# Moving norm products, store buffers, recurrence slots and first weight loads in a fused decoder layer

**Profile.** One profiled execution on the slowest core, in us unless ns is written; L12 is line 12 of the kernel. 1 busy time (PEld: TensorE's weight loads), 2 busy tenths in 40 slices (PEclk: granted clock), 3 DMA queues, 4 the chain that ended last, 5 costly groups with the idle time before them and its releaser, 6 DMA issues.

```text
span 1454.2 us, 25261 instructions; the slowest of 8 cores (1438.0 to 1454.2 us)
## 1 busy us (share of the span) xinstructions
PE 1357.8 (93%) x7718; PEld 722.3 (50%) x7789; DVE 856.2 (59%) x1613; ACT 539.9 (37%) x1263; POOL 379.9 (26%) x512
## 2 busy tenths in 40 slices
PE   4899999899789999999889977999999999999996
PEld 1344444344346566665445433444444555665664
DVE  1444454547468667776855655666676554554656
ACT  3201001568433233435667554333423442103025
POOL 1000010201224344443510343444444220100002
PEclk9899999999899999999999999999999999999998
DMA  8954544376598857575566862775765333635533
GB/s 185 219 83 69 78 69 60 69 164 149 145 184 224 198 110 124 109 144 99 90 149 152 178 146 55 137 145 102 153 129 98 60 68 62 119 63 88 96 72 131
DMA packets 107954, 173.62 MB, mean 119 GB/s; under 512 B 26392, under 2 KB 63280, under 8 KB 107824
## 3 DMA queue, kind: packets, MB, share of 16 engines
q0 software_dynamic: 26784, 86.16, 38.7%
q1 hardware_dynamic: 81040, 85.84, 20.0%
HBM read 219.95 MB, written 38.16 MB: 177 GB/s over the span
## 4 chain that ended last, share of the span: by engine, by line
PE 78%; DVE 5%; DMA 5%; ACT 5%; issue 4%; POOL 1%; SPq 1%; DVEq 0%; another core or an unknown queue 0%; ACTq 0%; POOLq 0%
PE pd L903 74%; PE pr L903 2%; DMA b_x<-xT 2%; ACT b_buf L1161 1%; DMA zg_t<-b_buf 1%; DVE b_xn L1419 1%; ACT L1161 1%; DVE b_buf L1419 1%; DMA b_buf<-st_ssd 1%; DVE b_x L1419 1%; ACT b_xn L1161 1%; DMA b_bca<-acum_t 1%; DMA qkb_t<-b_buf 1%; POOL b_bca L1679 0%; PE pr L1108 0%
## 5 line engine op out<-in xcount | busy, mean ns | idle before, releaser
L903 PE MATMUL pd<-b_xn,b_ring 128*128 128x384 bf16 (+3 forms) x4003 | 778.3, 351 | 39.7 <-DVE b_xn L1419 17.7
L903 PEld LDWEIGHTS pd<-b_xn,b_ring 128*128 128x128 bf16 (+1 forms) x4040 | 394.1, 99 | 396.1 <-issue 68.7
L1161 ACT ACTIVATE b_buf<-pd 128x384 f32<-128x384 f32 (+1 forms) x274 | 147.2, 540 | 522.2 <-PE pd L903 469.1
L903 PE MATMUL pd<-b_gT,b_ring 128*128 128x384 bf16 (+2 forms) x1784 | 333.8, 343 | 5.5 <-DVE b_x L1419 3.1
L1419 DVE SCALAR_TENSOR_TENSOR b_buf<-b_buf,pd 128x384 f32<-128x384 f32 (+1 forms) x220 | 133.4, 606 | 309.1 <-ACT b_buf L1161 309.1
L1689 POOL DMA_DIRECT2D b_ring<-wst x186 | 105.3, 566 | 693.3 <-PE pd L903 645.4
L903 PEld LDWEIGHTS pd<-b_gT,b_ring 128*128 128x128 bf16 x1800 | 173.0, 98 | 152.4 <-issue 8.9
L1419 DVE SCALAR_TENSOR_TENSOR b_x<-pd,b_x 128x384 f32<-128x384 f32 (+2 forms) x328 | 191.6, 596 | 79.7 <-PE pd L903 78.7
L1416 DVE TENSOR_TENSOR b_gT<-b_buf,pd 128x384 bf16<-128x384 f32 (+1 forms) x220 | 133.1, 605 | 42.2 <-PE pd L903 33.9
L903 PE MATMUL pd<-b_ring,b_xn 128*128 128x512 bf16 x394 | 94.2, 384 | 1.7 <-DVE b_x L1419 0.7
L1419 DVE SCALAR_TENSOR_TENSOR b_xn<-b_x,b_pv,b_rstd 128x384 bf16<-128x384 f32 (+1 forms) x92 | 74.2, 829 | 24.9 <-ACT b_rstd L1161 23.0
(11 more groups left out here) (154 smaller groups left out, 1047.8 us busy)
## 6 DMA issues: line engine op xcount, KB each, us to landing
b_ring<-wst POOLq DMA_DIRECT2D x120, 512.0 KB, 7.2
b_ring<-wst POOLq DMA_DIRECT2D x32, 384.0 KB, 6.4
b_ring<-wst POOLq DMA_DIRECT2D x32, 320.0 KB, 5.7
zg_t<-b_buf SPq DMA_DIRECT2D x34, 256.0 KB, 5.2
b_bca<-acum_t SPq DMA_DIRECT2D x17, 512.0 KB, 9.5
b_qkb<-qkb_t SPq DMA_DIRECT2D x17, 384.0 KB, 6.8
b_x<-xT SPq DMA_DIRECT2D x3, 1536.0 KB, 17.7
b_xc<-xc_t SPq DMA_DIRECT2D x17, 256.0 KB, 5.9
```

The lines of the kernel that those rows point to most:

```text
L903: return e.matmul(out, lhsT=lhsT, rhs=rhs, start=start, stop=stop)
L1161: return e.activation(out=out, in_=in_, func=func, **kw)
```

**Timings so far.**

| | value |
|---|---|
| time, median of 3 (lowest to highest) | 1456.96 us (1455.57 to 1462.35) |
| the profiled execution's own time, and its span | 1455.76 us, 1454.2 us |
| TensorE busy | 1357.8 us, 93% |
| VectorE, ScalarE, GpSimd busy | 59%, 37%, 26% |
| granted TensorE clock, mean by core | 0.98 to 0.986 |
| chain that ended last | TensorE 78%, VectorE 5%, DMA 5%, ScalarE 5%, issue 4% |
| TensorE waiting for VectorE's b_xn | 17.7 us in 16 waits |
| TensorE waiting for ScalarE's b_xn | 15.2 us in 6 waits |
| TensorE waiting for VectorE's b_buf (the gate's product) | 10.3 us in 4 waits |
| TensorE waiting for a DMA into b_xc | 4.8 us, once |

**Computes.**

```python
def _rms(x, w):
    xf = x.astype(jnp.float32)
    out = xf * lax.rsqrt(jnp.mean(xf * xf, axis=-1, keepdims=True) + EPS) * w.astype(jnp.float32)
    return out.astype(x.dtype)

def _swiglu(x, w_up, w_down):
    gate, up = jnp.split(x @ w_up, 2, axis=-1)
    return (jax.nn.silu(gate) * up) @ w_down

def _layer(x, ssd0, conv0, gla0, ...):
    x = x + 0.5 * _swiglu(_rms(x, g_ffn1), w_ffn1_in, w_ffn1_out)
    mix, new_state = _mixer(_rms(x, g_mix), ssd0, conv0, gla0, w_in, ...)
    x = x + mix
    x = x + 0.5 * _swiglu(_rms(x, g_ffn2), w_ffn2_in, w_ffn2_out)
    return x, new_state
# _mixer: z, xbc, dt, q, k, v, g, gk_lr = split(h @ w_in); SSD and GLA recurrences in chunks; concat(ssd, gla) @ w_out
```

**Patch.**

- Norm products: ScalarE's copies x times g, from which GpSimd makes its part of the normed tile, move from between the squares to behind the Exp that ends rstd.
- Empty slots: four in place of one ahead of the recurrence of the second half.
- Heads: HEAD becomes 5 (from 4) for the first half in FFN1, and 6 (from 5) for it in FFN2.
- Stores: the z and g projections of the first half use buffers 0 to 3, 10 and 11 in place of 0 to 5. Buffers 4 and 5 are also those of the gate's Tanh; 10 and 11 are t1 and t2 of the recurrence, whose first uses now wait for the stores.
- First loads: five weight blocks in place of four are issued ahead of the wait for x's second tile.

```diff
--- before.py
+++ after.py
@@ -165,6 +165,7 @@
 
 
 NOB = 8
+OB_ZG = (0, 1, 2, 3, 10, 11)
 OB_GATES, OB_XBC, OB_END, OB_LAST = (0, 1, 2, 3, 6, 7), (0, 1, 2, 3, 4, 5), (0, 1, 2, 3), (0, 1, 2, 3, 5, 7)
 TH, SC, PA = (4, 5), (6, 7), (6, 7, 8, 9)
 
@@ -233,7 +234,7 @@
     return out
 
 
-HEAD = {(0, 0): 4, (0, 1): 4, (1, 0): 5, (1, 1): 4}
+HEAD = {(0, 0): 5, (0, 1): 4, (1, 0): 6, (1, 1): 4}
 
 
 def ffn_units(f, h, norms, last, end=None):
@@ -349,7 +350,7 @@
 
 def rec_slots(h, offset):
 
-    slots = [[]] * 7 + sample_slots() if h == 0 else [[]]
+    slots = [[]] * 7 + sample_slots() if h == 0 else [[], [], [], []]
     ps = [p for p in CHUNKS[h] if p > 0]
     start = len(slots)
     for i, p in enumerate(ps):
@@ -446,8 +447,8 @@
     freed = {}
     for s in range(NR, len(prev)):
         freed.setdefault(last_use[prev[s]], []).append(s)
-    out = [("WL", s) for s in range(4)]
-    freed[("N2", 0, 0, 0, 7)] = list(range(4, NR))
+    out = [("WL", s) for s in range(5)]
+    freed[("N2", 0, 0, 0, 7)] = list(range(5, NR))
     pending, since = [], 0
     where = {u: k for k, u in enumerate(order)}
     for k, u in enumerate(order):
@@ -525,21 +526,19 @@
                 i["y1"] = y1pe
                 i["sqm"] = self.at[("N1", 0, 1, ti - 1)]["pe"] + 1 if u[:3] == ("NS", 0, 1) and ti > 0 else 0
                 i["xfree"] = max(xread[b] for b in cols_of(h, ti))
-                i["sq"], i["pooled"] = [], {}
-                kcs, bufs = pooled(*u[1:]) if k == "NS" else pooled_end(*u[1:])
-                for kc in range(8):
-                    c["ac"] += 1
-                    i["sq"].append(c["ac"])
-                    if kc in kcs:
-                        take(i, "gb" if k == "NS" else "ob", bufs, ("gx", c["gx"] + 1 + kcs.index(kc)))
-                        c["ac"] += 1
-                        i["pooled"][kc] = i["gb" if k == "NS" else "ob"][-1] + (c["ac"],)
+                c["ac"] += 8
             elif k in ("N1", "Y1"):
                 i["rstd"], rread = rread, {}
-                i["sq"] = self.at[("NS" if k == "N1" else "YS",) + u[1:]]["sq"]
+                i["sq"] = self.at[("NS" if k == "N1" else "YS",) + u[1:]]["ac"]
                 self.bank_rel.append(("ac", c["ac"] + 1))
                 c["pe"] += 1
                 c["ac"] += 2
+                i["pooled"] = {}
+                kcs, bufs = pooled(*u[1:]) if k == "N1" else pooled_end(*u[1:])
+                for n, kc in enumerate(kcs):
+                    take(i, "gb" if k == "N1" else "ob", bufs, ("gx", c["gx"] + 1 + n))
+                    c["ac"] += 1
+                    i["pooled"][kc] = i["gb" if k == "N1" else "ob"][-1] + (c["ac"],)
                 if k == "Y1":
                     y1pe = c["pe"]
             elif k == "N2":
@@ -547,7 +546,7 @@
                 i["rs"] = self.at[("N1", j, h, ti)]["ac"] + 2
                 i["sq"] = self.at[("N1", j, h, ti)]["pe"] + 1
                 i["xfree"] = max(xread[b] for b in cols_of(h, ti))
-                i["pool"] = self.at[("NS", j, h, ti)]["pooled"].get(kc)
+                i["pool"] = self.at[("N1", j, h, ti)]["pooled"].get(kc)
                 by = "gx" if i["pool"] else "dv"
                 c[by] += 1
                 rread[by] = c[by]
@@ -556,7 +555,7 @@
                 h, ti, kc = u[1:]
                 i["rs"] = self.at[("Y1", h, ti)]["ac"] + 2
                 i["x"] = self.xready[(h, ti, kc)]
-                i["pool"] = self.at[("YS", h, ti)]["pooled"].get(kc)
+                i["pool"] = self.at[("Y1", h, ti)]["pooled"].get(kc)
                 by = "gx" if i["pool"] else "dv"
                 if i["pool"]:
                     i["ob"] = [i["pool"][:2]]
@@ -624,7 +623,7 @@
                     self.bank_rel.append(("ac", c["ac"] + 1))
                     c["ac"] += 1
                     if k != "GD":
-                        take(i, "ob", OB_GATES if u[2] in ("v", 0, 1) else OB_XBC, None)
+                        take(i, "ob", OB_GATES if u[2] in ("v", 0, 1) else OB_ZG if k == "TM" and h == 0 else OB_XBC, None)
                     if k == "TM" and u[2] == "g":
                         c["pl"] += 1
                 else:
@@ -914,7 +913,7 @@
                 def sums(i, src, n):
                     b = bank(i["pe"])
                     for kc in range(8):
-                        at.wait_ge("ac", i["sq"][kc])
+                        at.wait_ge("ac", i["sq"] + kc + 1)
                         x = mm(b[:, 0:n], onesb, src(kc), kc == 0, kc == 7)
                     x.then_inc(sem["pe"], 1)
 
@@ -1160,35 +1159,29 @@
                 def act(out, in_, func, **kw):
                     return e.activation(out=out, in_=in_, func=func, **kw)
 
-                def squares(i, h, ti, dst, gcol):
+                def squares(i, h, ti, dst):
                     t0, n, gsl, xsl = xtile(h, ti)
                     for kc in range(8):
                         at.wait_ge("xk%d" % kc if (h, ti) == (0, 0) else "x1a" if (h, ti) == (0, 1) and kc < 4 else xsem[(h, min(ti, NTILE[h] - 1))], 16)
                         at.wait_ge("dv", i["xr"][kc])
                         act(dst(kc), xT[:, kc, gsl], AF.Square).then_inc(sem["ac"], 1)
-                        if kc in i["pooled"]:
-                            b, until, _ = i["pooled"][kc]
-                            if until:
-                                at.wait_ge(*until)
-                            at.wait_ge("pvg", 16)
-                            act(buf[b][:, 0:n], xT[:, kc, gsl], AF.Copy, scale=pv[:, gcol + kc:gcol + kc + 1]).then_inc(sem["ac"], 1)
 
                 def NS(i, j, h, ti):
                     t0, n, gsl, xsl = xtile(h, ti)
                     if (j, h) == (0, 1):
                         at.wait_ge("pe", i["sqm"])
-                        squares(i, h, ti, lambda kc: sqm[:, kc, 0:n], (PV_G1, PV_GM, PV_G2)[j])
+                        squares(i, h, ti, lambda kc: sqm[:, kc, 0:n])
                     else:
                         at.wait_ge("pe", i["xfree"])
-                        squares(i, h, ti, lambda kc: X[:, kc, xsl], (PV_G1, PV_GM, PV_G2)[j])
+                        squares(i, h, ti, lambda kc: X[:, kc, xsl])
 
                 def YS(i, h, ti):
                     n = xtile(h, ti)[1]
                     at.wait_ge("pe", WOE[1])
                     at.wait_ge("pe", i["y1"])
-                    squares(i, h, ti, lambda kc: sqm[:, kc, 0:n], PV_GF)
-
-                def rsqrt(i, h, ti):
+                    squares(i, h, ti, lambda kc: sqm[:, kc, 0:n])
+
+                def rsqrt(i, h, ti, gcol):
                     n = xtile(h, ti)[1]
                     at.wait_ge("pe", i["pe"] + 1)
                     for by, upto in i["rstd"].items():
@@ -1197,12 +1190,17 @@
                     act(rstd[:, 0:n], Dk[i["pe"] % 4][:, 0:n], AF.Ln, bias=epst, scale=1.0 / D).then_inc(sem["ac"], 1)
                     at.wait_ge("ac", i["ac"] + 1)
                     act(rstd[:, 0:n], rstd[:, 0:n], AF.Exp, scale=-0.5).then_inc(sem["ac"], 1)
+                    for kc, (b, until, _) in i["pooled"].items():
+                        if until:
+                            at.wait_ge(*until)
+                        at.wait_ge("pvg", 16)
+                        act(buf[b][:, 0:n], xT[:, kc, xtile(h, ti)[2]], AF.Copy, scale=pv[:, gcol + kc:gcol + kc + 1]).then_inc(sem["ac"], 1)
 
                 def N1(i, j, h, ti):
-                    rsqrt(i, h, ti)
+                    rsqrt(i, h, ti, (PV_G1, PV_GM, PV_G2)[j])
 
                 def Y1(i, h, ti):
-                    rsqrt(i, h, ti)
+                    rsqrt(i, h, ti, PV_GF)
 
                 def free(i, kind, k=0):
                     b, until = i[kind][k]
@@ -1584,6 +1582,8 @@
                 def ysum(p, b):
                     at.wait_ge("ac", P.dec_ready[p])
                     at.wait_ge("mty", 2 * p)
+                    if p == 0:
+                        at.wait_ge("ob10", 16 * P.kinds[(7, "g")][10])
                     tt(hs(t1), hs(Rk[1][:, 0:512]), bc(E3[:, p, 0:8].unsqueeze(2), [128, 8, 64]), ALU.mult).then_inc(sem["t1"], 1)
                     at.wait_ge("t1", 2 * p + 1)
                     at.wait_ge("yi", p + 1)
@@ -1684,7 +1684,7 @@
                         at.wait_ge("pe", P.slot_rel[P.prev[s]])
                     elif s == 1:
                         at.wait_ge("w0", 16)
-                    elif s == 4:
+                    elif s == 5:
                         at.wait_ge("x1", 16)
                     e.dma_start(out=slotv(s)[:, 0:cols], in_=wst_d[src, :, 0:cols]).then_inc(sem["w%d" % P.place[s]], 16)
 
@@ -1734,6 +1734,8 @@
                 def xd(p):
                     at.wait_ge("tz", 2 * p - 1)
                     at.wait_ge("xsb", 2 * p + 1)
+                    if p == 0:
+                        at.wait_ge("ob11", 16 * P.kinds[(7, "g")][11])
                     tt(hs(t2), hs(xs), bc(dsk.unsqueeze(2), [128, 8, 64]), ALU.mult).then_inc(sem["t2"], 1)
                     if p > 0:
```

**After the run.** New time over old: 0.9915, so faster.

The changed kernel took 0.9915 of the time before, with a 95% interval of [0.9894, 0.9937]: about 1444.8 us against 1457.14 us, or 12 us less. Its profiled execution took 1446.42 us and a second one 1446.49 us, 11 us less than 1457.14, and the mean of the eight spans is 9.4 us shorter. So the gain is 9 to 12 us.

The account below looks back on a forecast made before the run. TensorE is busy 93% of the span, so only its idle stretches and the lower clock around them can be won. Terms 6 + 3.5 + 4 + 2 = 15.5 us, 14 taken off 1457: 1443 us, range 1431 to 1455.

Parts of the forecast that it names:

- Stores: FFN gate: outputs leave the buffers its Tanh writes; 4 us for TensorE's wait at 387.99, 2 us for slow clock.
- Empty slots: Second half's recurrence starts three slots later, so its first load of xc is there; 3.5 us of 4.8 us idle.
- FFN2's head and the norm products: Sixth block on tile 0 covers tile 1's norm; moved copies bring rstd 1 to 2 us earlier; together 4 us.
- The begin: x's second tile 2.6 us later, stall about 7.6 us; fifth block on tile 0 hides norm waits; net 2 us.
- The other side: Later x tile keeps clock low, denser recurrence and six-block ring make new waits: 1460 us; chance of slower 0.07.

**Why the prediction was right in sum, and where its steps missed.**

The forecast was 1443 us, 14 us less than before; the changed kernel is 12 us faster by the ratio (0.9915 of the time before, 95% interval [0.9894, 0.9937]), and 9.4 us by the mean span of the cores. The main cause is twofold: the gate outputs' stores no longer hold the buffers of the Tanh in FFN1's second half (with the stores alone put back, the stretch from that half's first product to its first down product takes 77.2 us in place of 71.8), and the longer head with the later recurrence removes waits around FFN2's first half (with both put back, the stretch from the output product, WO, of the first half to that of the second takes 307.4 us in place of 302.2). Together 10.6 us. Against the kernel before, the same two stretches shrank by 4.0 and 6.3 us, 10.3 in all, so the sum agrees better than its two parts. The forecast's own terms came to 15.5 us, of which 14 were taken; measured they come to about 10.5: 5.4 for the stores, 5.2 for slots and head together, 0.8 for the begin, less 0.9 for the norm products at the one place where their cost is constant. That 14 came near 12 is in part luck.

- **Stores: right, 6 us forecast, 5.4 measured by putting them back, 4.0 against the kernel before.** The forecast was that a Tanh waits for a store of z or g into its own buffer, and TensorE behind it for 4.2 us, with 2 us of lower clock behind. With the old buffers put back ScalarE stood 3.61 us ahead of the Tanh's table load for such a store and TensorE 3.54 us; with the new ones TensorE's wait there was 1.20 us on one core and none on the others. The forecast took its 4.2 us from the slowest core, which had the longest; over eight cores this wait was 2.7 us before and 2.8 with the stores put back. With other, shorter waits TensorE's idle time in the stretch comes to 9.9 us with the stores put back and 5.9 with the new buffers, 4.1 of the 5.4 us. The other 1.3 go with the granted clock, 0.85 in place of 0.925 from 376 to 400 us (24 us x 0.075 is 1.8 us, an estimate). What stays is a wait of 2.3 to 4.6 us just before it, in which a gate projection waits for its own ring of six buffers; other buffers in a ring of the same length don't help that one.
- **Empty slots: mechanism right, size wrong.** 3.5 us were counted for a wait of 4.84 us for xc, which was the longest of the eight cores (mean 3.1). It vanished, but the slots were worth 2.8 us with the old head and no clear gain, 0.7 us, with the new one. On one core the waits at FFN2's first tile were 1.43 and 1.45 us with the one slot and the new head, and 0.46, 2.30 and 2.66 us with four slots, where one of 3.04 us came up at the second tile and one of 2.92 us went; TensorE's idle time in the stretch was 12.7 us either way. The step that failed is the sum of two terms as if independent, though both draw on idle time of one stretch.
- **FFN2's head and the norm products: 4 us together, too much.** The forecast had one more block on tile 0 to cover the next tile's norm, and the moved copies to let rstd come earlier. The head alone gave 2.4 us with the new slots and 4.5 us with the old. The norm products gave nothing: with them alone put back, the kernel took 0.9882 [0.9828, 0.9935] of the time before, no slower than with them moved. The forecast had rstd 1 to 2 us earlier at each tile change. At the mixer's norm it was not earlier at all: the sums stand at a fixed place in TensorE's order, 180.0 us behind the first down product in every kernel, and the Exp of rstd started 4.04 us after them with moved products (260.50 to 264.54) and 4.05 us with the products put back (260.72 to 264.77). At the two norms of FFN2's first half it was the same: 6.79 against 6.69 us and 4.15 against 4.16, on one core. Behind it the three copies took 1.93 us and held up the small Exp that VectorE waits for, whose own first product of the norm came later; that stretch took 42.9 us with them and 42.8 without. In FFN2 of the second half the Tanh stood behind the copies in the same way: TensorE waited 1.55 us for it, 0.61 with the products put back, and the stretch grew from 82.9 to 83.8 us on every core. The step missed was the order on ScalarE itself: work moved behind rstd stands ahead of the next Tanh.
- **The begin: both terms near, the net too high.** A later x tile was to cost 2.6 us and, for a net of 2, the fifth head block on tile 0 to give back 4.6. The stall for that tile grew from 5.04 to 7.69 us, as forecast. The net was 0.7 to 0.8 us and not 2. With four blocks loaded ahead of the tile, but the longer head kept, the first down product came at 77.6 us, against 80.6 with five and 81.5 before: the head is worth 3.9 us and the fifth early block costs 3.0. The norm products, which were moved too, take no part in it: with them alone put back it came at 80.4 us. The head doesn't need that block early: issued at 32.82 us it was there before TensorE asked for it. So of the whole change this part is a loss, hidden in the gain of the head.
- **The other side**, 1460 us by a clock that stays low and by a ring full of head blocks, did not come. On the slowest core the granted clock of 40 to 60 us rose from 0.80 to 0.86, and TensorE's wait list has no block of the ring in it.

On the DMA side the Trainium skill, in "DMA: Bandwidth & Descriptors", section "Issuing engines are not separate DMA queues", says that transfers issued from different engines end up on the same 16 DMA engines and interleave. The trace agrees: the weight block is issued by GpSimd's queue and x by SyncE's, their share was 0.96 to 1.01 in 20 to 30 us, and x came 2.5 us later for one block more.

What stays open: about 3 us between the mean spans with norm products moved and put back lie in stretches that differ by 2 us and more between cores of one execution, and no run here assigns them. The 5.2 us of slots and head are not seen in the whole time: with both put back one execution took 1446.29 us, as long as with all changes, though in the profiled one the mean span was 5.6 us longer. And with both put back the stretch is 307.4 us, not the 308.5 of the kernel before; these 1.1 us are less than the cores differ by, and no run assigns them.

**What to carry to other kernels.**

Don't let a buffer that a critical operation writes be one that only the landing of another's store releases; sharing and ring length are separate causes of such waits, and other buffers cure the first alone. Do not add up gains of two changes that hide idle time of one stretch: measure the square. Before operations are moved off one wait on an in-order engine, read what stands next on that engine, and load ahead of the tile that ends a stall only what is asked for during it.

**What the runs showed that was not expected.**

A small Exp on 128x8 values (0.19 us) held up VectorE at the mixer's norm: it waited 5.62 us for it with the copies ahead and 3.79 us without, and everything else on VectorE stood behind that wait. The stretch was no shorter without them (42.8 against 42.9 us), since other waits came up. And a mark in the middle of a merged program can move by 3.0 us with no work saved, as recurrence units crossed it: 93.0 against 96.7 us ahead of it, 209.2 against 206.2 behind.
